# Mixture-of-experts layer: down weights loaded in 8 KB runs, two neighbouring feature rows to a partition

### What does this kernel compute?

```python
def body(y, xs_b):
    rt, rw, e = xs_b
    xb = h_pad[rt]                                   # the tokens of one expert
    hid = jax.nn.silu(xb @ w1[e]) * (xb @ w3[e])     # w1, w3: 1024 x 256
    ob = (hid @ w2[e]) * rw[:, None]                 # w2: 256 x 1024
    return y.at[rt].add(ob.astype(y.dtype)), None
```

### What was edited?

Partition p of a down-weight buffer now holds rows 2p and 2p + 1 of w2, which are neighbours in memory, where it held rows p and p + 128. The sum over features then needs, for block f, features 2p + f. The transposes of full tiles therefore take columns f, f + 2, f + 4, ... of `hid`; the up products of half tiles take the weights' columns in the same way, so that their transpose stays as it was. The buffers, the down products and the order of all work are unchanged.

```diff
             def load_down(e, b):
                 w = a["exp_w2"][0, bass.ds(e, 1)].rearrange("o d f -> (o d) f")
-                sp.dma_start(w2[b], w.rearrange("(k p) n -> p k n", p=P)).then_inc(e_v[b], 16)
+                sp.dma_start(w2[b], w.rearrange("(p k) n -> p k n", k=FK)).then_inc(e_v[b], 16)
...
             def up_half(j, b, k):
+                w = w13[b][:, :, k, :].rearrange("p w (n f) -> p f w n", f=FK)
                 for f in range(FK):
                     mm = t.matmul(psum[HALF * f:HALF * (f + 1), 4 + j, :].rearrange("p (w n) -> p w n", w=2)[:, :, 0:P],
-                                  xgT[b % 2][:, k, P * j:P * j + HALF], w13[b][:, :, k, f * P:(f + 1) * P], start=(k == 0), stop=(k == KD - 1))
+                                  xgT[b % 2][:, k, P * j:P * j + HALF], w[:, f, :, :], start=(k == 0), stop=(k == KD - 1))
...
             def turn_tile(j):
                 for f in range(FK):
-                    mm = t.transpose(psum[:, 1, (FK * j + f) * P:(FK * j + f + 1) * P], hid[j][:, f * P:(f + 1) * P], ident[:, :])
+                    mm = t.transpose(psum[:, 1, (FK * j + f) * P:(FK * j + f + 1) * P], hid[j].rearrange("t (p f) -> t f p", f=FK)[:, f, :], ident[:, :])
```

### What does the profiler show before the change?

How to read it: one execution, slowest core, us unless ns; L and a number is a source line. 1 busy time by engine, 2 the same in 40 slices (tenths; PEclk the granted TensorE clock), 3 DMA queues, 4 the chain that set the end, 5 groups by cost and what they waited for, 6 DMA issues and landing times.

```text
span 2548.3 us, 33880 instructions
## 1 busy us (share of the span) xinstructions
PE 2439.7 (96%) x8606; PEld 1193.2 (47%) x8607; DVE 1128.9 (44%) x2668; ACT 492.1 (19%) x909; POOL 640.5 (25%) x653
## 2 busy tenths in 40 slices
PE   6999999999989999999999999899999999998995
PEld 3444555555445465555444555344444444443442
DVE  3365444443546555546244756433333333333331
ACT  3311333323311313323111122200000000000000
POOL 0000000000211000000211234654635544545541
PEclk9999999999989999999999999999999999999998
DMA  9122243431623232212434313588979999999993
GB/s 270 49 50 77 68 119 94 121 112 59 190 69 89 83 76 81 95 58 79 124 110 137 101 50 153 204 265 275 314 236 366 334 283 350 374 288 340 358 294 75
DMA packets 131508, 437.50 MB, mean 172 GB/s; under 512 B 22204, under 2 KB 24460, under 8 KB 114272
## 3 DMA queue, kind: packets, MB, share of 16 engines
q1 hardware_dynamic: 86784, 306.91, 34.7%
q0 software_dynamic: 44640, 129.49, 19.1%
HBM read 369.72 MB, written 73.93 MB: 174 GB/s over the span
## 4 chain that ended last, share of the span: by engine, by line
PE 92%; DMA 3%; DVE 1%; issue 1%; ACT 1%; POOL 0%; SPq 0%; DVEq 0%; ACTq 0%; POOLq 0%
PE psum L879 34%; PE psum L1283 17%; PE psum L1332 9%; PE psum L1137 6%; PE psum L1287 4%; PE psum L1154 4%; PE psum L1094 2%; PE psum L1338 2%; PE psum L1198 2%; DMA mem<-in_exp_w 2%; PE psum L973 2%; PE psum L963 2%; PE psum L982 2%; PE psum L1221 1%; DMA mem<-in_ada_w 1%
## 5 line engine op out<-in xcount | busy, mean ns | idle before, releaser
L879 PE MATMUL psum<-mem 128*128 128x512 f32 x2048 | 911.8, 595 | 2.0 <-ACT mem L1464 2.0
L879 PEld LDWEIGHTS psum<-mem 128*128 128x128 f32 x2048 | 378.0, 191 | 418.1 <-issue 417.1
L1283 PE MATMUL psum<-mem 128*128 x1008 | 448.3, 600 | 11.1 <-issue 6.5
L728 POOL DMA_INDIRECT mem<-h_d,idx x312 | 316.6, 1015 | 288.7 <-DVE idx L2426 164.7
L1283 PEld LDWEIGHTS psum<-mem 128*128 128x128 f32 x1008 | 191.8, 192 | 264.0 <-issue 263.6
L1332 PE MATMUL psum<-mem 128*128 128x512 f32 x504 | 236.0, 600 | 4.2 <-DMA mem<-in_exp_w 2.6
L2404 DVE TENSOR_TENSOR mem<-mem,psum 128x256 f32<-128x256 f32 x93 | 39.1, 421 | 401.1 <-ACT mem L1721 396.9
L733 POOL DMA_INDIRECT out_x<-mem,put x93 | 142.0, 1527 | 171.8 <-issue 171.5
L1511 ACT ACTIVATE mem<-psum 128x512 f32<-128x512 f32 x128 | 75.8, 596 | 495.1 <-PE psum L879 492.3
L1137 PE MATMUL psum<-mem 128*128 128x512 f32 x384 | 165.0, 592 | 0.0
L1721 ACT ACTIVATE mem<-psum 128x256 f32<-128x256 f32 x93 | 35.7, 384 | 626.8 <-PE psum L1283 499.1
(11 more groups left out here) (380 smaller groups left out, 2329.7 us busy)
## 6 DMA issues: line engine op xcount, KB each, us to landing
mem<-in_exp_w SPq DMA_DIRECT2D x201, 1024.0 KB, 6.6
mem<-in_w_in SPq DMA_DIRECT2D x16, 2048.0 KB, 13.8
proj_d<-mem SPq DMA_DIRECT2D x104, 256.0 KB, 2.0
mem<-in_ada_w POOLq DMA_DIRECT2D x16, 1024.0 KB, 5.9
mem<-proj_d POOLq DMA_DIRECT2D x56, 256.0 KB, 3.0
mem<-proj_d POOLq DMA_DIRECT2D x20, 512.0 KB, 4.8
mem<-in_ada_w SPq DMA_DIRECT2D x4, 2048.0 KB, 19.8
mem<-in_w_branch SPq DMA_DIRECT2D x3, 2048.0 KB, 8.2
```

The costliest lines, as they stand in the source:

```text
L728: g.indirect_dma_start(x[:, 2 * P * n:2 * P * (n + 1)], None, h2_q, bass.IndirectOffsetOnAxis(ap=idx[:, p, j, n:n + 1], axis=0), bounds_ch ...
L879: mm = t.matmul(bank(unit_bank(u)), l, r, start=(k == 0), stop=(k == KD - 1))
L1283: return t.matmul(bank(4 + j), xgT[r][:, k, P * j:P * (j + 1)], up_piece(h, r, k), start=(k == 0), stop=(k == KD - 1))
```

### What were the times without the change?

| | |
|---|---|
| measured time, median of 3 | 2547.34 us (2547.11 to 2550.98) |
| profiled execution: its own time, its span | 2550.53 us, 2548.3 us |
| PE busy, share of the span | 2439.7 us, 96% |
| DVE, POOL, ACT busy | 1128.9, 640.5, 492.1 us |
| mean granted TensorE clock | 0.987 of full speed |
| L1283, up product of a full tile | x1008, 600 ns |
| L1287, half of an up product of a half tile | x960, 382 ns |
| L1376, transpose of gated features of a full tile | x126, 273 ns median |
| expert weight transfers, 1024 KB each | x201, median 6.6 us from issue to landing |
| DMA packets of the whole run | 131508, 437.50 MB |

### Did it help?

The edit hardly moved the run time (+0.27%).

The changed kernel takes 2555.93 us (median of 15 runs, 2552.82 to 2561.83), the kernel before, beside it, 2549.96 us (15 runs, 2546.78 to 2551.93). The ratio is 1.0027, 95% interval 1.0019 to 1.0035: slower by about 6 to 7 us. The profiled execution took 2555.08 us with a span of 2552.7 us.

The account below looks back on a forecast made before the run. The prediction took TensorE to bound the expert stage. From 2547.3 us it took 4.5 us for down-weight waits and 0.5 us for the gather's wait, added nothing for strided reads, and gave 2542 us, range 2531 to 2555.

Parts of the forecast that it names:

- TensorE bounds the stage: Expert stage, from about 1650 us: TensorE busy 99.61 of 100 us in full tiles, 87.63 at 2300 to 2400.
- a third, 4.5 us, comes off the time: TensorE's waits for down weights: of 11.0 and 2.6 us, 13.6 together, a third goes, 4 to 5 us.
- fewer runs help only as far as a run costs time beside its bytes: Down-weight load, DMA engines full: 256 runs of 4 KB become 128 of 8 KB, the bytes stay 1 MB.
- The wait for gathered rows: The gather's wait through the transposing VectorE instruction, 4.1 us, may lose 1 us; the sum counts 0.5 us.
- A moving operand with a step of two elements is read at full rate: Half-tile up products: 32 stay at 3.60 us despite reading two elements apart, so nothing is added.
- 11 us for each 10% of slower reading: Half-tile up products: 30 groups of 32, 108 us in all, would cost this if strided reading were slower.
- The transposes add nothing: 126 transposes of gated features, 14 us in all: full-rate strided reads add nothing; each 10% slower would cost 1.4 us.
- a strided read at half rate: Half-tile products: 32 take 7.2 us, 30 groups add 108 us, 2655 us in all; slower had chance 0.14.

### Why was the prediction wrong?

I predicted 2542 us, a gain of about 5 us, in a range of 2531 to 2555 us; the time was 2555.93 us, and slower by 0.27% (0.19 to 0.35%).

**The main cause is the length of the runs in the down-weight load.** The whole change with its down weights loaded in 4 KB runs took 2552.53 us (ratio 1.0011), in 8 KB runs 2555.93 us (1.0027): about 0.16% of the 0.27%, 4 us, is the run length. With only the load changed, 8 KB runs took 2554.18 us (1.0015) and 4 KB runs with the same placement of rows 2551.20 us (1.0005). Each interval is some 0.1% to either side; that both pairs fall the same way is what carries the reading. The traces show what happens with it: in 8 KB runs the weights come sooner (8.4 us from issue to landing on average, 9.0 to 9.2 with 4 KB), but VectorE waits longer for GpSimd's gathers and scatters, which share the DMA engines, and TensorE then waits for VectorE in place of the weights. The rest of the loss, some 0.1%, is what the change with 4 KB runs still costs, with the strided reads in it; the interval of that kernel, 1.0002 to 1.0020, leaves the size open.

Point by point:

- *TensorE bounds the stage, and loses most where light experts follow each other and the DMA engines are full.* Right: full tiles stayed at 99.65 of 100 us busy, and the item times of the kernels drift apart in light stretches.
- *Only TensorE's waits for the down weights, 13.6 us, can give something; a third, 4.5 us, comes off the time.* This step failed: it took a shorter wait for weights to be a shorter time. The waits did fall, by 9.0 us, to 4.6. But TensorE's waits for VectorE rose by 8.9 us, from 2.1 to 11.0, so that both together were 15.7 us before and 15.6 after. The step took a run's length to matter only to its own queue ("fewer runs help only as far as a run costs time beside its bytes"). With the DMA engines full, GpSimd's queue fared worse: from 1900 to 2200 us VectorE's wait for scatters went from 26.0 to 33.2 us and for gathers from 3.8 to 9.7 us. The weighing of an item's result stands behind the wait for a scatter in VectorE's program, and it frees the down product's banks; TensorE waited 5.0 and 2.4 us for it, where it had waited 1.6 us. With 4 KB runs in the changed kernel VectorE's two waits were 25.6 and 5.5 us, and TensorE's for weights 13.1 us. One kernel goes against the simple reading: with 8 KB runs and full tiles' up products that also read with a step of two (7.20 us for 16 in place of 6.87), TensorE's waits were exchanged as here (4.6 us for weights, 8.9 for VectorE), but VectorE waited only 24.6 us for scatters from 1900 to 2200 us, so the pace of TensorE matters too. The Trainium skill, DMA: Bandwidth & Descriptors, section Queues, rings and completion order, has each engine take turns between the queues that have work and change over only when a packet is drained, a packet there being typically some 9 to 17 descriptors. The traces are in line with a longer turn of the weights' queue, but do not show the turns: in the records of DMA packets from 1900 to 2200 us, each of which is one run, a 4 KB packet of GpSimd's queue took 255 ns on average before, 262 ns with the load alone, 258 ns with that load in 4 KB runs, and 264 and 257 ns for the change with 8 and 4 KB runs.
- *The wait for gathered rows, 4.1 us, may lose 1 us.* It is 5.2 us after, so the sign was wrong. Most of it was misplaced too: 3.6 of the 4.1 us are one wait that ends at 1621 us, for the first item, and that wait is 3.1 to 4.1 us in seven traces of kernels with either load. The rest went from 0.5 to 1.1 us.
- *A moving operand with a step of two elements is read at full rate, so nothing is added.* Wrong, and this term was put at nothing with no row that showed such a read. 32 half-tile products took 3.78 us in place of 3.60, 5.4 us over 30 groups. The Trainium skill, SBUF — State Buffer, section Door 1: The DMA port swizzle, says that fp32 can be read with a step of up to four elements for free. Here the measurement decides: a step of two costs 5% of a product, and a kernel that read so in the full tiles' up products as well took 7.20 us for 16 of them in place of 6.87, and 2572.36 us in all.
- *What that costs in time* is less than the 5.4 us: with the half-tile reads alone the kernel took 2549.81 us, ratio 1.0005 (0.9996 to 1.0014). Some of it falls where TensorE waits for weights in light items, and about 1 us may be a better granted clock in those runs (0.988 on average against 0.987). The prediction's rate of 11 us for each 10% of slower reading was too high in time for the same reasons, not as TensorE's work.
- *The transposes add nothing.* Right in time (2548.68 us with them alone, 1.0001), though the weight load ahead of one takes longer, 196 ns in place of 140.
- *The strongest way to a slower time is a strided read at half rate, 2655 us.* It named the smaller of the two causes found at twenty times its size (108 us against 5.4), and not the larger one.

Still open: whether the DMA engines change queues once a run or by another rule, for which it would take a record of one engine's turns; whether it is the run's length or the load's coming as two transfers that helps with 4 KB runs, as the two were changed together; and where about half of the 4 us of the run length lies, since idle time of TensorE shows only 1.9 us of it. The time that the half-tile reads cost is known only as 0 to 3.6 us.

### What carries over to other kernels?

In this kernel the length of one queue's runs changed how long another queue's transfers were waited for. Where the DMA engines are full, look, before making one queue's runs longer, for the engine that waits for another queue's small transfers, and at what waits for that engine. A wait that gets shorter is no gain by itself: here 9.0 us fewer waits for weights came with 8.9 us more for VectorE, and the kernel got slower. A change that needs such a strided read on TensorE can be priced with the 5% of each product that it cost here, and tried where TensorE has slack.

### What did the runs show of the hardware?

- A moving fp32 operand with a step of two elements cost TensorE 5%, alone (6.87 to 7.20 us for 16 products of 512 columns) and with two half-width products side by side (3.60 to 3.78 us for 32 of 256 columns). A stationary operand read so raised the weight load of a 128x128 transpose from a median of 140 to 196 ns; most of it is hidden, since a pair of transposes took 0.23 us against 0.22.
- A weight packet of 4 KB took 172 ns and one of 8 KB 330 ns on average (1900 to 2200 us, before and with the load alone), so doubling the run saves only 4% of the load's own DMA time. With 8 KB runs VectorE waited 33 to 34 us for scatters in that stretch (the change, the load alone), and 25 to 26 us in all five kernels with 4 KB runs; but in the kernel with 8 KB runs whose full-tile products were slower it was 24.6 us. The packets of GpSimd's queue took 262 to 265 ns in all three kernels with 8 KB runs, 255 to 258 ns in the five with 4 KB.
